# Modulation of a two-layer diffusion backbone computed inside its merge and score stages, in four column groups

### Which function is being tuned?

```python
def layer(x, cond, grid, s0, l):
    mod = jax.nn.silu(cond) @ ada_w[l] + ada_b[l]
    sh1, sc1, gt1, sh2, sc2, gt2 = jnp.split(mod[:, None, :], 6, axis=-1)
    h = rmsnorm(x, norm1_g[l]) * (1 + sc1) + sh1
    proj = h @ w_in[l]
    ...
    merged = ga * (ya @ w_a_out[l]) + gb * (yb @ w_b_out[l]) + gc * (yc @ w_c_out[l])
    x = x + gt1 * (merged @ w_out[l])
    h2 = rmsnorm(x, norm2_g[l]) * (1 + sc2) + sh2
    x = x + gt2 * peer(h2, peer_wq[l], peer_keys[l], peer_u[l], peer_v[l])
```

### Which lines change?

The stages for masks, x, the parameters of layer 0 and a part of the modulation are one stage, `stage_prologue`. It asks for x first, then for four column blocks of ada_w (512 columns each, sections 0 and 1 of layer 0); all 20 parameter loads are issued by ScalarE. The other eight blocks of layer 0 are loaded and multiplied in `stage_merge` of layer 0, one for each output block, and all twelve of layer 1 in `stage_scores` of layer 0, three a quarter. `stage_params` for layer 1 stands between the second norm and the scores of layer 0. `stage_modulation` is gone.

A block is multiplied in another form: `m.silu_c` has 32 columns (30 of them zero), and the eight contraction blocks go to four column groups in turn, each summing two of them (`ada_products`). ScalarE copies the 128 rows out, and `ada_turn` turns them and sums the groups with one product against `m.pick`, which has ones at rows 0, 32, 64, 96 and 1, 33, 65, 97. `take_sections` adds the bias. PSUM for this comes from the rings: merge has three tiles instead of four, scores one score tile instead of two. The loops over layers, merge blocks and quarters are unrolled in the program; the loop over head pairs stays. The row offset of the expert tables is a constant instead of a one-column tile, and the copies into `m.gate2` move from the modulation to the start of the scores.

```diff
-        self.silu_c = sb("silu_c", [P, KB, 2])
+        self.silu_c = sb("silu_c", [P, KB, 32])
+        self.pick = sb("pick", [P, 2])
...
+def ada_products(eng, m, bank, half):
+
+    for i in range(2):
+        for j in range(4):
+            mm = eng.matmul(bank[32 * j:32 * j + 32, :], m.silu_c[:, 2 * j + i, :], half[:, 2 * j + i, :],
+                            start=(i == 0), stop=(i == 1))
+    return mm
...
+def ada_turn(eng, m, bank, n, rows):
+
+    for b in range(4):
+        mm = eng.matmul(bank[:, 8 * n + 2 * b:8 * n + 2 * b + 2], rows[:, P * b:P * b + P], m.pick[:, :],
+                        start=True, stop=True)
+    return mm
...
+def take_sections(ch, m, bank, s0, s1):
+
+    eng = ch.eng
+    mod = m.mod[:, s0:s1, :, :].rearrange("p s b c -> p (s b) c")
+    turned = bank[:, 16 * s0:16 * s1].rearrange("p (b c) -> p b c", c=2)
+    n = (s1 - s0) * KB
+    bias = m.par[:, 0, R_ADA + s0 * KB:R_ADA + s1 * KB].unsqueeze(2).to_broadcast([P, n, 2])
+    ch(eng.tensor_tensor(mod, turned, bias, ALU.add))
+    for i, (sec, r) in enumerate(((SC1, R_N1), (SC2, R_N2))):
+        if s0 <= sec < s1:
+            gain = m.par[:, 1, r:r + KB].unsqueeze(2).to_broadcast([P, KB, 2])
+            ch(eng.tensor_scalar(m.scale[:, i], m.mod[:, sec], 1.0, None, ALU.add))
+            ch(eng.tensor_tensor(m.scale[:, i], m.scale[:, i], gain, ALU.mult))
...
+            eng.dma_start(xt[:, 4, :], d["x_prompt"][0]).then_inc(x_in, 16)
+            eng.dma_start(xt[:, 0:4, :], d["x_sample"][0].rearrange("(t p) c -> p t c", p=P)).then_inc(x_in, 16)
+            for n in range(4):
+                eng.dma_start(half[n], ada[0, n]).then_inc(ada_in[n], 16)
...
+            eng.wait_ge(ready, 1)
+            eng.wait_ge(p_in, 16 * len(loads))
+            turn_params(eng, m, prow, m.bank(0), p_turned)
+            eng.wait_ge(x_in, 32)
+            for n in range(TILES * KB // 4):
+                t, k0 = n // 2, 4 * (n % 2)
+                if n >= 4:
+                    eng.wait_ge(x_out, n - 3)
+                for j in range(4):
+                    mm = eng.transpose(m.bank(4 + n % 4)[:, P * j:P * j + P], xt[:, t, P * (k0 + j):P * (k0 + j) + P],
+                                       m.ident[:, :])
+                mm.then_inc(x_turned, 1)
...
+            eng.wait_ge(silu, 1)
+            for n in range(4):
+                eng.wait_ge(ada_in[n], 16)
+                if n >= 2:
+                    eng.wait_ge(rows_out, n - 1)
+                ada_products(eng, m, m.bank(1 + n % 2), half[n]).then_inc(multiplied, 1)
+            for n in range(4):
+                eng.wait_ge(rows_out, n + 1)
+                ada_turn(eng, m, m.bank(3), n, rows[n % 2]).then_inc(sections, 1)
...
+            load_params(eng, prow, loads, p_in)
+            eng.wait_ge(p_out, 1)
...
+                eng.activation(rows[n % 2], m.bank(1 + n % 2), ACT.Copy).then_inc(rows_out, 1)
...
+            eng.wait_ge(sections, 4)
+            take_sections(ch, m, m.bank(3), SH1, GT1)
...
-            with eng.Fori(0, KB) as db:
+            for db in range(KB):
+                if l == 0:
+                    if db >= 2:
+                        eng.wait_ge(multiplied, db - 1)
+                    eng.dma_start(half[db % 2], ada[0, 4 + db]).then_inc(ada_in[db % 2], 16)
...
-                        ps = m.ps[(6 * odd + i) % 4]
+                        ps = m.ps[i % 3]
...
-                            eng.wait_ge(gates, db * 3 + (j + 2))
+                            eng.wait_ge(values, db * 3 + (j + 5))
                         else:
-                            eng.wait_ge(values, db * 3 + (j + 5))
+                            eng.wait_ge(gates, db * 3 + (j + 3))
...
+                        if l == 0 and i == 1:
+                            eng.wait_ge(ada_in[db % 2], 16 * (db // 2 + 1))
+                            if db >= 1:
+                                eng.wait_ge(rows_out, db)
+                            ada_products(eng, m, m.bank(6), half[db % 2]).then_inc(multiplied, 1)
+                        if l == 0 and i == 4:
+                            eng.wait_ge(rows_out, db + 1)
+                            ada_turn(eng, m, m.bank(7), 4 + db, rows).then_inc(turned, 1)
...
+                        if l == 0 and j == 1:
+                            eng.wait_ge(multiplied, db + 1)
+                            if db >= 1:
+                                eng.wait_ge(turned, db)
+                            eng.activation(rows, m.bank(6), ACT.Copy).then_inc(rows_out, 1)
...
+            if l == 0:
+                ch = Chain(eng, sec)
+                eng.wait_ge(turned, KB)
+                take_sections(ch, m, m.bank(7), GT1, GT2 + 1)
...
         eng.wait_ge(q_out, quarter * 8 + (2 * i + 6))
-        eng.wait_ge(s_out, quarter * 4 + (i + 1))
+        eng.wait_ge(s_out, quarter * 4 + (i + 2))
         for t in range(TILES):
-            mm = eng.matmul(m.ps[2 + i % 2][:, P * t:P * t + P], qt[:, i % 2, P * t:P * t + P], kt[:, i % 2, :],
+            mm = eng.matmul(m.ps[2][:, P * t:P * t + P], qt[:, i % 2, P * t:P * t + P], kt[:, i % 2, :],
                             start=True, stop=True)
         mm.then_inc(s_done, 1)
...
+                    if next_mod and i < 3:
+                        n = 3 * quarter + i
+                        if n >= 2:
+                            eng.wait_ge(multiplied, n - 1)
+                        eng.dma_start(half[n % 2], ada[l + 1, n]).then_inc(ada_in[n % 2], 16)
...
+                    if next_mod and i >= 1:
+                        eng.wait_ge(rows_out, 3 * quarter + i)
+                        ada_turn(eng, m, m.bank(7), 3 * quarter + i - 1, ada_rows).then_inc(sections, 1)
+                    if next_mod and i < 3:
+                        n = 3 * quarter + i
+                        eng.wait_ge(ada_in[n % 2], 16 * (n // 2 + 1))
+                        if n >= 1:
+                            eng.wait_ge(rows_out, n)
+                        ada_products(eng, m, m.bank(6), half[n % 2]).then_inc(multiplied, 1)
...
+                    if next_mod and i < 3:
+                        n = 3 * quarter + i
+                        eng.wait_ge(multiplied, n + 1)
+                        if n >= 1:
+                            eng.wait_ge(sections, n)
+                        eng.activation(ada_rows, m.bank(6), ACT.Copy).then_inc(rows_out, 1)
...
-            with eng.Fori(0, 4) as quarter:
+            for quarter in range(4):
...
+            if next_mod:
+                ch = Chain(eng, sec)
+                eng.wait_ge(sections, ADA_HALVES)
+                take_sections(ch, m, m.bank(7), SH1, GT2 + 1)
...
-        stage_constants(m)
-        stage_load_x(m)
-        with nc.Fori(0, LAYERS) as l:
-            stage_params(m, l)
-            stage_modulation(m, l)
+        stage_prologue(m)
+        for l in range(LAYERS):
             stage_norm(m, 0)
...
+            if l + 1 < LAYERS:
+                stage_params(m, l + 1)
```

More of the change, by code:

```diff
@@ L270, in _ @@
             eng.wait_ge(landed, 16 * len(loads))
[L271 to L280 removed]
+            turn_params(eng, m, rows, m.bank(0), turned)
         @block.vector
@@ L354, in stage_modulation @@
+            take_params(ch, m, m.bank(0))
     st.close()
@@ L1259, in stage_merge @@
     done, gates, values, dve = s("done"), s("gates"), s("values"), s("dve")
+    ada_in = [s(f"ada{i}") for i in range(2)]
+    multiplied, rows_out, turned = s("ada_multiplied"), s("ada_rows_out"), s("sections_turned")
+    sec = s("sections")
     m.used = 0
@@ L1282, in _ @@
             eng.sem_inc(done, 6)
-            with eng.Fori(0, KB // 2) as pair:
+            for pair in range(KB // 2):
                 for odd in range(2):
```

242 lines of the change are left out of this document (102 added, 140 removed).

### Where does the old version spend its time?

How to read it: one execution, slowest core, us unless ns; L and a number is a source line. 1 busy time by engine, 2 the same in 40 slices (tenths; PEclk the granted TensorE clock), 3 DMA queues, 4 the chain that set the end, 5 groups by cost and what they waited for, 6 DMA issues and landing times. The chain is left out here.

```text
span 9045.2 us, 84921 instructions
## 1 busy us (share of the span) xinstructions
PE 6950.9 (77%) x31018; PEld 3878.5 (43%) x31018; DVE 4507.1 (50%) x9785; ACT 1327.0 (15%) x2578; POOL 3167.1 (35%) x2993
## 2 busy tenths in 40 slices
PE   6888888889870666767978888888898616766678
PEld 2777777745440111111227777777454301111112
DVE  1555455460189565655125555445502885655541
ACT  1222222210010000000012222222101100000000
POOL 0101100100007777777600100011000177777775
PEclk8999999999985999999989999989999759999999
DMA  3000000012118999999930000001121299999998
GB/s 139 14 12 9 10 10 9 13 40 61 47 31 309 366 377 370 379 380 406 385 134 9 9 10 9 9 11 28 35 60 43 68 321 376 380 378 370 378 407 328
DMA packets 627162, 1522.30 MB, mean 168 GB/s; under 512 B 56546, under 2 KB 285560, under 8 KB 626808
## 3 DMA queue, kind: packets, MB, share of 16 engines
q0 software_dynamic: 368640, 1342.34, 39.1%
q1 hardware_dynamic: 257600, 174.74, 6.4%
q10 hardware_dynamic: 568, 0.22, 0.0%
HBM read 1513.43 MB, written 3.67 MB: 168 GB/s over the span
## 5 line engine op out<-in xcount | busy, mean ns | idle before, releaser
L1788 PE MATMUL ps<-arena,h 128*32 128x512 f32 x5120 | 2293.3, 604 | 846.5 <-DMA arena<-peer_v,arena 842.6
L1711 DVE CUSTOM_DVE_ANT_0 arena<-arena,ya 128x1024 f32<-128x1024 f32 x1280 | 1547.0, 1225 | 1144.0 <-DMA arena<-peer_u,arena 1127.6
L424 PE MATMUL ps<-h,w 128*128 128x512 f32 x5056 | 1474.0, 452 | 311.7 <-issue 131.6
L1664 POOL DMA_INDIRECT arena<-peer_u,arena x1280 | 1372.7, 1072 | 896.3 <-DVEq L1700 493.6
L1788 PEld LDWEIGHTS ps<-arena,h 128*32 128x32 f32 x5120 | 459.3, 109 | 2668.1 <-DMA arena<-peer_v,arena 1834.8
L1676 POOL DMA_INDIRECT arena<-peer_v,arena x1280 | 1396.5, 1091 | 400.8 <-issue 243.2
L424 PEld LDWEIGHTS ps<-h,w 128*128 128x128 f32 x5056 | 811.6, 199 | 967.5 <-issue 903.5
L690 POOL MEMSET arena<- 64x640 f32 (+1 forms) x80 | 44.7, 559 | 1847.9 <-POOLq L83 1844.2
L966 DVE TENSOR_TENSOR arena<-ps,level 128x512 f32<-128x512 f32 (+1 forms) x480 | 273.2, 600 | 478.4 <-PE ps L757 476.1
L1749 ACT ACTIVATE arena<-arena 128x4 f32<-128x4 f32 x320 | 66.1, 207 | 2994.9 <-DVEq L1716 2994.9
L763 PE MATMUL ps<-arena 128*128 128x128 f32 x3200 | 409.3, 285 | 51.9 <-DVE arena L966 51.9
(11 more groups left out here) (285 smaller groups left out, 8517.8 us busy)
## 6 DMA issues: line engine op xcount, KB each, us to landing
w<-w_in SPq DMA_DIRECT2D x132, 512.0 KB, 4.0
arena<-ada_w SPq DMA_DIRECT2D x24, 2048.0 KB, 12.2
arena<-peer_u,arena POOLq DMA_INDIRECT x1280, 6.2
arena<-peer_v,arena POOLq DMA_INDIRECT x1280, 6.5
w<-peer_wq SPq DMA_DIRECT2D x32, 512.0 KB, 6.5
w<-w_a_out SPq DMA_DIRECT2D x16, 512.0 KB, 4.0
w<-w_out SPq DMA_DIRECT2D x16, 512.0 KB, 4.2
w<-w_b_out SPq DMA_DIRECT2D x16, 256.0 KB, 2.7
```

Of the source, the lines that this page charges most:

```text
L424: mm = eng.matmul(psum[:, c0:c0 + n], m.w[:, slot, k, :], src[:, k, c0:c0 + n], start=(k == 0), stop=(k == KB - 1))
L1664: eng.indirect_dma_start(ub[:, n % RING, :], None, ut, off).then_inc(u_in[n % RING], 16)
L1711: eng.tensor_tensor_reduce(ub[:, r, :], ub[:, r, :], rows[:, t, :], 1.0, 0.0, ALU.mult, ALU.add, hid[:, i:i + 1]).then_inc(u_free, 1)
L1788: mm = eng.matmul(m.ps[(t - 1) % 2][32 * j:32 * j + 32, c0:c0 + 512], wide[:, j, 32 * k:32 * k + 32], vb[:, r, c0:c0 + 512], start=(k == 0 ...
```

### How long did it take before?

| | us |
|---|---|
| median of 3 runs | 9028.4 |
| lowest and highest | 9026.03, 9040.72 |
| the profiled execution's own time | 9047.0 |
| its span, first to last instruction | 9045.2 |
| TensorE busy | 6950.9 (77%) |
| VectorE busy | 4507.1 (50%) |
| GpSimd busy | 3167.1 (35%) |
| ScalarE busy | 1327.0 (15%) |
| ada_w, 24 DMAs of 2048 KB, median from issue to landing | 12.2 |

### What was expected?

TensorE was taken to bound modulation and merge, VectorE narrowly the scores. Terms -102 - 120 + 10 + 45 + 43 - 3 = -127 took the 9028.4 us median to 8901, range 8862 to 8952 (forecast's own 8875 to 8928, chance 0.76).

### What happened to the run time?

The kernel now needs 2.3% less time.

| | us |
|---|---|
| median before, 4 runs beside the changed kernel | 9034.56 (9026.03 to 9061.06) |
| median after, 4 runs | 8831.33 (8819.8 to 8846.07) |
| ratio, 95% interval | 0.9771 [0.9745, 0.9797] |
| the profiled execution's own time, its span | 8819.8, 8818.0 |

The kernel became 2.3% faster, 203 us by the medians. The direction was right and the size was not.

What follows compares the result with a forecast made beforehand.

Steps and rivals of the forecast that it cites:

- opening: Start to first norm: norm at 54 us instead of 156.2, so -102 us, bounds -115 to -90.
- layer 1, parameters and modulation: Layer boundary: both leave the path, the norm follows the retrieval by one barrier, -120 us, nearly certain.
- parameters of layer 1 in layer 0: Between norm and scores of layer 0: the loads are covered by nothing, +10 us, from 8 to at most 13.
- merge, layer 0: First weights wait behind a 2 MB transfer (+5.5), eight blocks and turns on dense TensorE (+38.8), sections (+0.7): +45 us.
- scores, layer 0, for the blocks: Blocks and turns before projects 2 and 3 delay VectorE's passes: +43 us, bounds +20 and +77.
- loops unrolled: Six VectorE pauses of 0.81 us at the heads of scores quarters and some register work disappear: -3 us.
- the price of a block, 3.9 us: Eight products of 512 ada_w columns on TensorE, one record overlapping at each group change; bounds 6.8 and 1.7 us.
- four groups fully side by side: Rival: the column groups overlap completely on TensorE, 1.7 us a block, total 8862 us; chance 0.06.
- the bound of 41: Opening: earliest first norm, at 41 us, if the last transfer alone sets it (31 + 3.9 + 6).
- ScalarE changes tables twice a block: Merge of layer 0: these changes fall in idle stretches of 12 us and cost nothing.
- the transfers hidden in merge and scores: Later ada_w transfers are issued early enough to cost nothing; rival, exposed at 7.8 us each: 9057 us, chance 0.02.
- the ring of three tiles: Merge: shrinking the PSUM ring from four tiles to three costs nothing in either layer.

Runs made afterwards that it cites:

- the unrolled kernel: The kernel before with only its loops over layers, merge blocks and quarters unrolled, nothing moved: 9008.27 us, ratio 0.9980 to the kernel before.
- in series: The changed kernel with all eight products of a block writing column group 0 and one group turned: 8939.98 us, ratio 0.9909 to the kernel before.
- the run with the other order: The changed kernel with blocks of the scores placed behind the score that a copy waits for, not between projections feeding VectorE: 8819.46 us, ratio 0.9763.
- again: Either kernel, unchanged, profiled once more: the kernel before 9024.13 us in one run; the changed kernel 8832.95 us, ratio 0.9779 to the kernel before.
- the new form alone: The kernel before with four column groups and m.pick in its own modulation stage, nothing moved: 9010.44 us, ratio 0.9982.
- other order within a block: The changed kernel with a block's two loops exchanged, so each column group gets both its products in a row: 8830.28 us, ratio 0.9784.
- addresses: The changed kernel with its new constants placed so that every older tensor keeps its on-chip address: 8839.86 us, ratio 0.9792.
- the new orders: Changed kernel with merge weights issued before ada_w (8841.18 us), scores blocks placed elsewhere (8819.46), or both plus opening turns put between blocks (8822.99).

### Why was the prediction wrong, point by point?

| term | forecast | measured |
|---|---|---|
| opening | -102 | -112 |
| layer 1, parameters and modulation | -120 | -120 |
| parameters of layer 1 in layer 0 | +10 | +9 |
| merge, layer 0 | +45 | +31 |
| scores, layer 0, for the blocks | +43 | +30 |
| loops unrolled | -3 | -17 |
| sum | -127 | -179 |

The stages are from the first pair of profiles, the blocks' share of the scores is taken against the unrolled kernel, and the loops are the median of the run with the loops alone.

**The step that failed is the price of a block, 3.9 us.** It measured 1.85 in the merge and 1.8 in the opening. With 1.7 in its place the prediction's own sum gives 8862, the rival's time; the measured 8831 lies lower still, by the loops and the last paragraph of this section. The prediction read the pitch of 1.27 us between two gathered rows as TensorE's own ("where its data is ready"), and from it took an overlap of one record for each change of group. But the bracket of the very rows it used says `<-DMA arena<-peer_v,arena`: TensorE was waiting for the transfer there. The stretch ahead of that place in the kernel before, by busy time:

```profile
4400.00:4500.00 100.00, 100.00 (x311) 27.66 (x310) 0.00 (x0) 0.00 (x0) 72.28 (x78) 1.00 1.03 408
```

The DMA engines' busy share is 1.03, at 408 GB/s (from 4504 to 4508, in the very rows that were used, it is 1.03 at 409); a gathered row of 512 KB takes 1.28 us at that rate, so the pitch is the transfer's. The semaphores agree: the last of the increments for a row comes at 4505.94, 4507.22 and 4508.51, and TensorE begins that row 0.04 us later each time. A pitch that a transfer sets bounds the engine's own from above only. It could not decide between 3.9 and 1.7, and 1.7 was the other bound. The rival "four groups fully side by side" was given 0.06 on the strength of this row, and it is what happens. The rule of the Trainium skill that stood with it ("TensorEngine Tiling (Array Packing)", section Theoretical Speedup, up to 4x) agrees with the trace: 7.05 us in series against 1.92 is 3.7 times. The drain at a change of tiling mode, which the Trainium skill, "TensorEngine Tiling (Array Packing)", states in its section Tiling Modes, would have to show at the block's borders. No run isolates it; what there is to hold it is small: a block holds the queue for 1.85 us where its four passes are 1.72, and the product behind it takes 2029.34 - 2020.58 = 8.76 us where one without a block takes 8.65, some 0.2 us together.

The term hangs on it in three places:
- *Merge.* From its first weight load the stage is 387.6 - 357.0 = 30.6 longer. TensorE's first product starts 10.75 us behind that load (1905.93 - 1895.18) in place of 4.33, which is 6.4, not 5.5. VectorE's sections at the end were priced at 0.7, and their three steps take about that. Eight blocks and turns were priced at 38.8 and cost the remaining 23.5, or 2.9 each: 1.85 and 0.81 for what stands in the queue, 0.3 for the products around them.
- *Scores.* (The rows below are TensorE's timeline of the changed kernel in the second quarter, and its busy time in two stretches of it, columns as in the earlier trace rows.) Against the unrolled kernel, 273.8 - 243.8 = 30, not 43. The mechanism was right: the pass of VectorE starts late behind each block that stands ahead of a projection, and a block elsewhere costs little (the run with the other order has 248.1, 4.3 us over the unrolled kernel). By the block's true price the prediction's own working gives 3 x 2 x 2.7 + 7.2 + 0.7 = 24. The missing 6 are of the size of what the clock takes, 3 x 2.5: in each quarter but the first the turn and block behind the exponential and the first score run at the lower level, 2541.29 to 2546.50 in the rows here, 5.2 us for the pair where others take 2.7. TensorE had waited there before the score (4.63 us in the first row below), and the granted clock of that stretch is 0.50, the level of 1.2 GHz; of a later turn and block in the same quarter it is 1.00. The forecast had put that into the range alone.

```profile
2539.00 2.50 PE L1595 MATMUL ps<-arena 128*128 128x128 f32 x10 [4.63 <-ACT arena L1660]
2541.29 1.71 PE L209 MATMUL ps<-pick,arena 128*128 128x2 f32 x8
2542.92 3.64 PE L201 MATMUL ps<-arena,silu_c 128*32 128x512 f32 x16
2546.50 8.99 PE L448 MATMUL ps<-h,w 128*128 128x512 f32 x32
```

```profile
2541.30:2546.50 5.20, 5.20 (x26) 2.21 (x25) 4.51 (x18) 0.71 (x1) 0.00 (x0) 0.50 0.02 5
2555.50:2559.20 3.70, 3.70 (x35) 2.33 (x34) 1.47 (x8) 1.58 (x3) 0.00 (x0) 1.00 0.00 0
```

- *Opening.* Two of the four blocks were put at the lower clock; three ran at the full one. Blocks of 1.8 us also make the last transfer the limit (its products start at 33.16, "about 31" was the forecast of its landing), and the turns at the lower clock take back 3.2 (6.99 against the 3.75 of the second profile of the same kernel, where the norm starts at 40.8). Norm at 44.5 or 40.8, not 54. That the bound of 41 comes so near is in part luck: in it the transfer landed 2 us too early and the block took 2 us too long.

**The second is the loops, -3 for -17.** Only VectorE's pause at a loop's head was counted. The table load in each quarter stood in the rows between the exponential and the first score, as part of "score 0 runs at E+2.7", and was taken to stay. After unrolling that score stands at E+1.1 (2539.00 in the rows just shown, for the exponential at 2537.95). In passing, "ScalarE changes tables twice a block" in the merge is false: neither kernel has a table load there, so it cost nothing for another reason than the one given.

**Right:** layer 1 (to 0.5 us), the parameters, the start of the opening's products, the transfers hidden in merge and scores (TensorE waits for ada_w nowhere there), the ring of three tiles (layer 1's merge 356.9 against 357.1), and that the scores pay only where VectorE is made to wait.

**The rest of the 200 us.** The medians differ by 203 and 201 us, the terms give 179. Part of the gap goes with the loops. The stages that neither the moves nor the scores touch, without the retrievals, add up over both layers to 4249.6, 4249.0 and 4247.5 us in the three profiles of kernels with loops (before, again, the new form alone), and to 4239.3 to 4244.5 in the nine profiles of unrolled kernels, of which the run with the loops alone has 4240.8. So unrolling takes some 7 us from stages for which the prediction had put almost nothing, beside some 14 in the two scores stages (13.7 in the run with the loops alone). That makes 21, within the 9 to 26 us of the whole run, of whose median the table's -17 is. Which steps of those stages became shorter is not shown.

The other part is the retrieval. Over the four profiles of kernels with the changed kernel's work (changed, again, other order within a block, addresses) and the two of before, its mean a layer is 1778.9 against 1788.5, which would close the sum. But over all profiles, 16 retrievals with the moves have a mean of 1781.7 (1770.6 to 1792.6), the 8 without them 1788.5 (1778.3 to 1803.6). The spread within each is 7 to 8 us, which puts the difference of 7 at about two of its own uncertainties. Whether these 14 us for two layers are the change's or chance stays open, and the run with the older addresses does not settle it.

For the same reason the new orders are told from their stages, 6 to 7 us in the merge, 25 in the scores, 2 to 6 in the opening. In a total none comes out clear of noise: the largest gives 8819 against 8831 and 8833 us, half of its 25, and the intervals of the ratios overlap (0.9747 to 0.9779 against 0.9760 to 0.9798).

### What carries over to other kernels?

Before a pitch is taken for an engine's speed, read what ended the idle time in front of it: a pitch that a transfer sets is an upper bound and nothing more, and the rival below it deserves a chance accordingly. Products with 32 output rows, as here, can be spread over four column groups with partial sums, for about a quarter of the time (1.92 us against 7.05), but that pays only where the transfer is off the path. Where one kernel's stage differs between two profiles, as the opening did by 3.7 us, take more than one profile before a gain of that size is credited to a change. And where work is strewn into a stage that another engine limits, put it behind the instruction which that engine waits for: the same blocks cost 30 us in one place and 4 in another.

### What did the runs show of the hardware?

- Float32 products of 128 rows by 512 columns into four column groups of one PSUM bank ran four at a time, with 0.43 us from one four to the next, and the order in which the groups come didn't matter (15.4 and 15.5 us for eight blocks, against 7.05 us for one block in a single group).
- In a hardware loop a copy behind an exponential brought a table load of 1.283 us every time; the same code unrolled needed one for the stage, and the copies none.
- Products with two moving columns took 0.21 us a record at a granted clock of 0.52 and 0.12 at 1.00. In the opening of one and the same kernel, behind a wait for a transfer, they took 6.99 us in one execution and 3.75 in the next.
- The retrieval, which gathers at up to 408 GB/s, took 1770.6 to 1803.6 us over 24 stages in 12 profiles, and 1772.7 and 1790.2 us in two executions of one kernel, more than many edits elsewhere are worth.
